# Two more of the weight-block sums of a Strassen-like up-projection by accumulating DMA, and VectorE's splits ahead of its combinations

## The chip, the cores and the metric

The kernel runs on one core of one Trainium2 chip. Its time is the device time of that core in microseconds; before the change it is 2354.52 us in the median of 3 runs (2354.06 to 2355.02). TensorE (PE) multiplies, VectorE (DVE) and ScalarE (ACT) work element by element, GpSimd (POOL) does the same more slowly and issues DMAs of its own queue (q0), SyncE (SP) issues most of the weight loads (q1).

## The reference

Two blocks follow each other on 512 tokens of width 1024. The first has two layers (a gated recurrence, then sparse attention), each with a feed-forward part; the second has a gated feed-forward part, an indexed attention with a pooling branch, and another gated feed-forward part. The change touches only the two gated feed-forward parts of the second block:

```python
def swiglu(x, w_gate, w_up, w_down):
    return (jax.nn.silu(x @ w_gate) * (x @ w_up)) @ w_down

# second_block
x = x + 0.5 * swiglu(rms_norm(x, ffn1_norm[l]), ffn1_w_gate[l], ffn1_w_up[l], ffn1_w_down[l])
...
x = x + 0.5 * swiglu(rms_norm(x, ffn2_norm[l]), ffn2_w_gate[l], ffn2_w_up[l], ffn2_w_down[l])
```

The width of the hidden part is 2816, all numbers are float32.

## The kernel before

Every weight tile of 128x1024 is split in two: ACT makes a high part (`w_hi`, a copy rounded for the multiplier), DVE the rest (`w_lo` = raw - high), and PE adds three products (high by high, high by low, low by high). A tile with its two parts is a unit; `scalar_split` and `vector_split` make them, the semaphores `w_high` and `w_low` tell of them.

The hidden width is done in 11 groups of 256 columns. In the two passes `ffn_c` and `ffn_d` groups 0 and 1 are done plainly and the 9 groups from 2 to 10 by a scheme after Strassen and Winograd: gate weights and up weights, each in two halves of the inner dimension, form a 2x2 block matrix (a11, a12 of the gate, a21, a22 of the up weights), the activations another one (features `b..` and their differences `t1` to `t4`), and seven products stand for eight. The order on every engine is p5, p1, p7, p6, p2, p4, p3 (the table `PRODUCTS`). Each product is one unit: 24 matmuls of 256 columns into a PSUM bank named X, Y, Z or W.

The weights of p5, p6 and p3 are sums built one after the other in one buffer, the chain: s1 = a21 + a22 for p5, s2 = s1 + a11 for p6, s4 = s2 + a12 for p3 (the signs are in the features and the combinations). Another buffer, third, holds a11 + a21 for p7. Loads by SP bring the opening block of chain and third and the plain blocks a11, a12, a22. POOL adds a22 to the chain and a21 to third by a DMA that reads the block from memory again and accumulates into the buffer (`gpsimd_sums`, line 3094). DVE makes the other two sums from the loaded blocks (`summed`, line 2598), as soon as the `w_lo` of the product before has read the buffer. The buffers exist twice, for odd and even groups.

There are three pairs of `w_hi` and `w_lo`, so unit n+3 is split when PE has finished unit n. ACT's order is written out in `scalar_fast_up`: the `w_hi` of n+3, then for p1 a copy of bank X to `u2`, for p3 the silu of the gate. DVE's order is in `vector_fast_up`: it waits for PE to finish unit n, does that unit's combinations (for p6: `u2` at line 2611, `u3` at 2613, `up1` at 2615; for p2 `gate0`; for p4 `up0`; for p3 `gate1`, `gate2` and `scaled` at 2625 to 2628), then `split(n + 3)`, which is the `w_lo` and behind it a sum where one is due. PE (`tensor_fast_up`) waits ahead of p2 for ACT's copy, ahead of p4 for `u3`, ahead of p3 for `up1`, since these products add into banks that have to be read first.

```python
        elif not opens:
            pe.wait_ge(*K["up_part"].at((tag, g, "up1" if product == "p3" else "u3")))
```

Of the kernel before, what the change touches and what calls it, by code (L numbers as in the profile page):

```python
# [8 lines left out]
ALU = mybir.AluOpType  # L9
# [13 lines left out]
SPL = 2  # L23
# [101 lines left out]
hg_key hg_total gated_g rotated_q rotated_k pool_step  # L125
silu hid_high
mod_rows mod_rows_kept squares_by_vector final_step hid_scaled pool_mean
first_copied up_part w_sum feature_raw feature_made
""".split()


# [326 lines left out]
PLAIN_GROUPS = 2  # L458
# [11 lines left out]
LAST_READ = {"chain": "p3", "third": "p7", "a11": "p1", "a12": "p2", "a22": "p4"}  # L470


SUMMED_AFTER = {"p5": "p6", "p6": "p3"}
ADDED = {"p6": "a11", "p3": "a12"}


def fast_order():
    return [(g, p) for g in range(PLAIN_GROUPS, UP_GROUPS) for p in PRODUCTS]

# [1 line left out]
def fast_slot(g, name):  # L481
    return ("chain", "third", "a11", "a12", "a22").index(name) + (0 if g % 2 else 5)
# [51 lines left out]
def raw_free(K, e, key, before):  # L534

    if type(key) is tuple and key[1] == PLAIN_GROUPS:
        e.wait_ge(*K["unit_multiplied"].at(K.unit[key[0], 0] - 1))
    if type(before) is tuple:
        tag, g, name = before
        e.wait_ge(*K["w_low"].at(K.unit[tag, g, LAST_READ[name]]))  # L540
        for product, added in ADDED.items():
            if added == name:
                e.wait_ge(*K["w_sum"].at((tag, g, PRODUCTS[product][0])))
    elif before is not None:
        e.wait_ge(*w_low(K, before))

# [535 lines left out]
def tensor_fast_up(K, tag, emptied):  # L1082

    pe, ps = K.pe, K.ps
    for g, product in fast_order():
        u, (_, feature, role) = K.unit[tag, g, product], PRODUCTS[product]
        bank, opens = fast_bank(tag, g, role), product in OPENING
        if g < PLAIN_GROUPS + 2:
            emptied(g - 2)
        elif opens:  # L1090
            pe.wait_ge(*K["up_part"].at((tag, g - 2, FREED_BY[role])))
        if product == "p2":
            pe.wait_ge(*K["first_copied"].at((tag, g)))
        elif not opens:
            pe.wait_ge(*K["up_part"].at((tag, g, "up1" if product == "p3" else "u3")))
        if feature.startswith("t"):
            pe.wait_ge(*K["h_low"].at((tag, feature)))
        pe.wait_ge(*K["w_low"].at(u))
        hi, lo = K.hi(u), K.lo(u)
        for kt in range(4):  # L1100
            m_hi, m_lo = K.moving(feature, kt)
            for f in range(2):
                out, w = ps[:, bank, f * 256:f * 256 + 256], slice(kt * 256 + f * P, kt * 256 + (f + 1) * P)
                K.nc.tensor.matmul(out, hi[:, w], m_hi, start=opens and kt == f == 0, stop=False, skip_group_check=True)  # L1104
                K.nc.tensor.matmul(out, hi[:, w], m_lo, start=False, stop=False, skip_group_check=True)  # L1105
                ins = K.nc.tensor.matmul(out, lo[:, w], m_hi, start=False, stop=kt == 3, skip_group_check=True)  # L1106
        ins.then_inc(*K["unit_multiplied"].up(u))
# [437 lines left out]
def scalar_split(K, u):  # L1545
    if u >= len(K.units):
        return
    act = K.act
    width, fast = K.units[u]
    if fast is not None and fast[2] in SUMMED_AFTER.values():  # L1550
        act.wait_ge(*K["w_sum"].at((*fast[:2], PRODUCTS[fast[2]][0])))
    elif fast is not None and fast[2] in WEIGHTS_IN:
        act.wait_ge(*K.sum_landed[sum_signal(fast[1], WEIGHTS_IN[fast[2]])].at((*fast[:2], PRODUCTS[fast[2]][0])))
    else:
        act.wait_ge(*K.raw_landed[K.raw_slot(u)].at(u if fast is None else (*fast[:2], PRODUCTS[fast[2]][0])))
    if K.slot_before[u] is not None:
        act.wait_ge(*K["unit_multiplied"].at(K.slot_before[u]))
    K.nc.scalar.activation(K.half(K.hi(u), width), K.half(K.raw(u), width), ACT.Copy) \  # L1558
        .then_inc(*K["w_high"].up(u))
# [251 lines left out]
def scalar_features(K, tag, u):  # L1811

    before = PLAIN_BEFORE[tag]
    if 3 <= u < 5:
        for kt in range(4 * (u - 3), 4 * (u - 3) + 4):
            K.act.wait_ge(*K["x_new"].at((before, kt)))
            K.nc.scalar.activation(K.features_raw[:, kt, :], K.xT[:, kt, :], ACT.Copy, scale=K.plain_gain[before][:, kt:kt + 1]) \
                .then_inc(*K["feature_raw"].up((tag, kt)))
    for name in {5: ("t1",), 6: ("t3", "t2"), 7: ("t4",)}.get(u, ()):
        K.act.wait_ge(*K["feature_made"].at((tag, name)))  # L1820
        K.nc.scalar.activation(K.feat[name][:, :, 0, :], K.feat_raw[name][:, :, 1, :], ACT.Copy).then_inc(*K["h_high"].up((tag, name)))


def scalar_fast_up(K, tag):
# [364 lines left out]
def vector_split(K, u):  # L2189
    if u >= len(K.units):  # L2190
        return
    dve = K.dve
    dve.wait_ge(*K["w_high"].at(u))
    width = K.units[u][0]
    hi = K.half(K.hi(u), width).bitcast(F32)
    K.nc.vector.tensor_tensor(K.half(K.lo(u), width), K.half(K.raw(u), width), hi, ALU.subtract) \  # L2196
        .then_inc(*K["w_low"].up(u))
# [336 lines left out]
def vector_features(K, tag, u):  # L2534

    nc, dve, raw = K.nc, K.dve, K.features_raw
    early, late = slice(0, 256), slice(256, 512)
    if u in (4, 5):
        for kt in range(4 * u - 16, 4 * u - 12):
            dve.wait_ge(*K["feature_raw"].at((tag, kt)))  # L2540

    def made(name, a, b):
        nc.vector.tensor_tensor(K.feat_raw[name][:, :, 1, :], a, b, ALU.subtract).then_inc(*K["feature_made"].up((tag, name)))

    def low(name):
        dve.wait_ge(*K["h_high"].at((tag, name)))
        nc.vector.tensor_tensor(K.feat[name][:, :, 1, :], K.feat_raw[name][:, :, 1, :], K.feat[name][:, :, 0, :].bitcast(F32), ALU.subtract) \
            .then_inc(*K["h_low"].up((tag, name)))

    if u == 4:  # L2550
        made("t1", raw[:, 0:4, early], raw[:, 0:4, late])
    elif u == 5:
        made("t3", raw[:, 0:4, late], raw[:, 4:8, late])
        dve.wait_ge(*K["feature_made"].at((tag, "t3")))
        made("t2", raw[:, 0:4, early], K.feat_raw["t3"][:, :, 1, :])
        low("t1")
    elif u == 6:
        dve.wait_ge(*K["feature_made"].at((tag, "t2")))
        made("t4", raw[:, 4:8, early], K.feat_raw["t2"][:, :, 1, :])
        low("t3")  # L2560
    elif u == 7:
        dve.wait_ge(*K["h_high"].at((tag, "t2")))
        low("t2")
        low("t4")


def vector_fast_up(K, tag):
# [14 lines left out]
        dve.wait_ge(*part(g, "scaled"))  # L2582
        nc.vector.tensor_tensor(two(g), two(g), gate_buf[:, :, :], ALU.mult).then_inc(*K["hid_gated"].up((tag, g)))

    def split(n):

        if n < len(order) + SPL:
            vector_split(K, first + n)
        summed(n)

    def summed(n):

        if n < len(order) and order[n][1] in SUMMED_AFTER:
            g, product = order[n][0], SUMMED_AFTER[order[n][1]]
            chain, block = K.w_raw[fast_slot(g, "chain")][:, :], ADDED[product]
            dve.wait_ge(*K["w_low"].at(first + n))
            dve.wait_ge(*K.raw_landed[fast_slot(g, block)].at((tag, g, block)))
            nc.vector.tensor_tensor(chain, chain, K.w_raw[fast_slot(g, block)][:, :], ALU.add)                 .then_inc(*K["w_sum"].up((tag, g, PRODUCTS[product][0])))

    order = fast_order()  # L2600
    summed(0)
    split(2)
    for n, (g, product) in enumerate(order):
        if product == "p5" and g > PLAIN_GROUPS:
            gated(g - 1)
        elif product == "p7" and before == "ffn_b" and g - PLAIN_GROUPS < KD:
            vector_final_x(K, g - PLAIN_GROUPS)
# [16 lines left out]
        elif product == "p3":  # L2624
# [1 line left out]
            dve.wait_ge(*part(g, "gate1"))  # L2626
            nc.vector.tensor_tensor(gate_buf[:, :, late], gate_buf[:, :, late], over(late, 256), ALU.mult).then_inc(*made(g, "gate2"))
            nc.vector.tensor_tensor(two(g), two(g), over(slice(0, S), S), ALU.mult).then_inc(*made(g, "scaled"))
        split(n + 3)
        if g == UP_GROUPS - 1 and product in ("p4", "p3"):  # L2630
            vector_hid_low(K, tag, int(product == "p3"))
    gated(UP_GROUPS - 1)
# [455 lines left out]
def gpsimd_sums(K, tag):  # L3088

    def add(g, name, block, after, value):  # L3090
        slot = fast_slot(g, after)
        K.pool.wait_ge(*value)
        out = K.w_raw[slot][:, :].rearrange("p (kk c) -> p kk c", kk=4)
        K.nc.gpsimd.dma_start(out, K.blocks[tag, g, block], accum_op=ALU.add).then_inc(*K.sum_landed[sum_signal(g, after)].up((tag, g, name), 16))  # L3094

    def landed(g, name):
        return K.raw_landed[fast_slot(g, name)].at((tag, g, name))

    def first(g):
        add(g, "s1", "a22", "chain", landed(g, "chain"))  # L3100

    def third(g):
        add(g, "s3", "a21", "third", landed(g, "third"))

    for g in range(PLAIN_GROUPS, UP_GROUPS):
        first(g)
        third(g)


def gpsimd_squares(K, tag):  # L3110
# [299 lines left out]
```

## Time and profile before

| | |
|---|---|
| time, median of 3 runs | 2354.52 us (2354.06 to 2355.02) |
| the profiled execution | 2354.06 us, its span 2352.8 us |
| PE, DVE, ACT, POOL busy | 98%, 60%, 41%, 22% of the span |
| fast groups of `ffn_c` | from 1469 to 1663 us of the span |
| fast groups of `ffn_d` | from 2036 to 2229 us |
| read from memory | 271.82 MB |

A row of a timeline begins with its start in us from the start of the span and its duration; in brackets stands how long the engine was idle before it and what ended that. Line numbers are those of the kernel before. Matmuls overlap in the records: one of 256 columns takes 0.28 us from start to end, and the next starts 0.12 us after it.

### The profile page before, as it was taken

The numbers are of one execution on the slowest core, as the hardware profiler recorded it, in microseconds if no ns is written. First come the engines' busy times: TensorE is split into PE (matmuls) and PEld (weight loads), VectorE is DVE, ScalarE is ACT, GpSimd is POOL, SyncE is SP. The second block draws the span as 40 slices with busy tenths as digits, with TensorE's granted clock in tenths as the row PEclk, the third lists the DMA queues.
The fourth block names the chain that finished last, engine by engine and source line by source line (L and its number), as shares of the span: only waits on it lengthen the run. The fifth ranks groups of instructions, "written<-read, shape, count | busy, mean of one in ns | idle before, by whom it ended". The sixth has DMA issues, their size and how long they took to land.

```text
span 2352.8 us, 30674 instructions
## 1 busy us (share of the span) xinstructions
PE 2305.4 (98%) x12379; PEld 1937.9 (82%) x12379; DVE 1405.6 (60%) x1977; ACT 974.6 (41%) x1440; POOL 512.4 (22%) x511
## 2 busy tenths in 40 slices
PE   7999999999999999999999999999999999999999
PEld 5888877888787877777888888999888778799987
DVE  6555765555324446726455335898555984688844
ACT  4322345544223448733233235444344363444432
POOL 0111523445002038810000010010010771011000
PEclk9999999999999999999999999999999999999999
DMA  8664035656223210022332325775233212677332
GB/s 297 189 197 152 1 106 164 194 181 194 93 95 108 90 57 1 1 63 81 101 97 90 104 93 161 170 182 142 81 106 93 81 36 72 179 185 183 91 98 81
DMA packets 196707, 275.93 MB, mean 117 GB/s; under 512 B 14601, under 2 KB 138054, under 8 KB 196566
## 3 DMA queue, kind: packets, MB, share of 16 engines
q1 hardware_dynamic: 164628, 210.36, 28.4%
q0 software_dynamic: 31632, 63.41, 11.4%
q8 instruction: 98, 1.61, 0.3%
q14 instruction: 43, 0.35, 0.0%
q10 hardware_dynamic: 306, 0.19, 0.0%
HBM read 271.82 MB, written 2.10 MB: 116 GB/s over the span
## 4 chain that ended last, share of the span: by engine, by line
PE 86%; DVE 7%; POOL 3%; issue 2%; ACT 1%; DMA 1%; ACTq 0%; SPq 0%; POOLq 0%; DVEq 0%
PE ps L708 63%; PE ps L1104 5%; PE ps L1106 5%; PE ps L1105 5%; DVE w_lo L2196 1%; DVE dsa_mask L2904 1%; POOL hg_k L3180 1%; PE ps L1230 1%; POOL nsa_p L3270 1%; PE ps L1246 1%; DVE small L2902 1%; PE ps L680 1%; DVE h_lo L2293 1%; PE ps L1220 0%; PE ps L1219 0%
## 5 line engine op out<-in xcount | busy, mean ns | idle before, releaser
L2196 DVE TENSOR_TENSOR w_lo<-w_raw,w_hi 128x1024 fp32r<-128x1024 f32 (+1 forms) x412 | 511.3, 1241 | 772.5 <-ACT w_hi L1558 772.0
L1558 ACT ACTIVATE w_hi<-w_raw 128x1024 fp32r<-128x1024 f32 (+1 forms) x418 | 438.3, 1049 | 1031.2 <-PE ps L708 836.1
L708 PE MATMUL ps<-h_hi,w_hi 128*128 128x512 f32 x1352 | 532.9, 394 | 3.8 <-DVE w_lo L2196 2.3
L708 PE MATMUL ps<-h_lo,w_hi 128*128 128x512 f32 x1352 | 526.8, 390 | 0.0
L708 PE MATMUL ps<-h_hi,w_lo 128*128 128x512 f32 x1352 | 526.6, 389 | 0.0
L708 PEld LDWEIGHTS ps<-h_hi,w_hi 128*128 128x128 f32 x1352 | 253.3, 187 | 69.7 <-DVE w_lo L2196 7.5
L708 PEld LDWEIGHTS ps<-h_hi,w_lo 128*128 128x128 f32 x1352 | 253.3, 187 | 53.8
L708 PEld LDWEIGHTS ps<-h_lo,w_hi 128*128 128x128 f32 x1352 | 253.4, 187 | 53.4 <-issue 1.7
L1104 PE MATMUL ps<-feat_t,w_hi 128*128 128x256 f32 x576 | 164.9, 286 | 9.9 <-DVE w_lo L2196 9.9
L1105 PE MATMUL ps<-feat_t,w_hi 128*128 128x256 f32 x576 | 164.6, 286 | 0.0
L1106 PE MATMUL ps<-feat_t,w_lo 128*128 128x256 f32 x576 | 164.5, 286 | 0.0
L708 PE MATMUL ps<-hid_hi,w_hi 128*128 128x512 f32 x352 | 138.2, 393 | 0.0
L708 PE MATMUL ps<-hid_lo,w_hi 128*128 128x512 f32 x352 | 137.1, 389 | 0.0
L708 PE MATMUL ps<-hid_hi,w_lo 128*128 128x512 f32 x352 | 137.0, 389 | 0.0
L3094 POOL DMA_DIRECT2D w_raw<-in_ffn_w_up x36 | 46.9, 1568 | 386.6 <-DMA w_raw<-in_ffn_w_up 386.6
L1104 PE MATMUL ps<-h_hi,w_hi 128*128 128x256 f32 x432 | 122.3, 283 | 0.0
L1106 PE MATMUL ps<-h_hi,w_lo 128*128 128x256 f32 x432 | 122.3, 283 | 0.0
L1105 PE MATMUL ps<-h_lo,w_hi 128*128 128x256 f32 x432 | 122.3, 283 | 0.0
L1104 PEld LDWEIGHTS ps<-feat_t,w_hi 128*128 128x128 f32 x576 | 112.3, 195 | 10.3 <-issue 10.2
L1105 PEld LDWEIGHTS ps<-feat_t,w_hi 128*128 128x128 f32 x576 | 112.2, 195 | 0.1
L1106 PEld LDWEIGHTS ps<-feat_t,w_lo 128*128 128x128 f32 x576 | 112.1, 195 | 0.0
L708 PE MATMUL ps<-ring_hi,w_hi 128*128 128x512 f32 x264 | 103.1, 390 | 1.5 <-DVE ring_lo L2638 1.5
(440 smaller groups left out, 4157.7 us busy)
## 6 DMA issues: line engine op xcount, KB each, us to landing
w_raw<-in_ffn_w_up SPq DMA_DIRECT2D x192, 256.0 KB, 3.1
w_raw<-in_ffn_w_down SPq DMA_DIRECT2D x176, 256.0 KB, 2.9
m_raw<-in_ada_w POOLq DMA_DIRECT2D x80, 512.0 KB, 4.5
w_raw<-in_ffn_w_gate SPq DMA_DIRECT2D x54, 512.0 KB, 5.6
w_raw<-in_ffn_w_up SPq DMA_DIRECT2D x36, 512.0 KB, 3.8
w_raw<-in_ffn_w_up POOLq DMA_DIRECT2D x36, 512.0 KB, 8.1
w_raw<-in_hg_w_in SPq DMA_DIRECT2D x64, 256.0 KB, 3.0
w_raw<-in_nsa_w_in SPq DMA_DIRECT2D x40, 256.0 KB, 2.9
```

Of the source, the lines that this page charges most:

```text
L680: K.nc.tensor.matmul(K.ps[:, norm_bank(tag), :], K.ones, src[:, :], start=start, stop=kt == order[-1]) \
L708: ins = K.nc.tensor.matmul(out, lhsT, rhs, start=start, stop=stop)
L1104: K.nc.tensor.matmul(out, hi[:, w], m_hi, start=opens and kt == f == 0, stop=False, skip_group_check=True)
L1105: K.nc.tensor.matmul(out, hi[:, w], m_lo, start=False, stop=False, skip_group_check=True)
L1106: ins = K.nc.tensor.matmul(out, lo[:, w], m_hi, start=False, stop=kt == 3, skip_group_check=True)
L1230: ins = nc.tensor.transpose(K.ps[:, bank, n * P:(n + 1) * P], K.n_p[u % 3][:, at:at + P], K.ident)
L1246: ins = nc.tensor.matmul(K.ps[own_rows(u), OUT_BANK, k * P:S], K.nv[:, k, 64 * i + 256 * br:64 * i + 256 * br + 64], K.n_pT[u % 2][:, KEY_ ...
L1558: K.nc.scalar.activation(K.half(K.hi(u), width), K.half(K.raw(u), width), ACT.Copy) \
L2196: K.nc.vector.tensor_tensor(K.half(K.lo(u), width), K.half(K.raw(u), width), hi, ALU.subtract) \
L2293: nc.vector.scalar_tensor_tensor(lo, t, bias(kt), hi, ALU.add, ALU.subtract).then_inc(*K["h_low"].up((h_tag, kt)))
L2902: nc.vector.max(mx8, m).then_inc(*K["topk_max"].up((t, n)))
L3094: K.nc.gpsimd.dma_start(out, K.blocks[tag, g, block], accum_op=ALU.add).then_inc(*K.sum_landed[sum_signal(g, after)].up((tag, g, name), 16))
```

## The change

The sums for p6 and p3 are no longer made by DVE but by two more accumulating DMAs of POOL (second, a11 into the chain once p5's `w_lo` is made, and fourth, a12 once p6's `w_lo` is made). POOL's order is now second(g), first(g+1), fourth(g), third(g+1). ACT waits for those DMAs where it waited for DVE's sums (`WEIGHTS_IN` holds both chain products), and SP no longer waits for DVE's sums before it loads a11 and a12 again. DVE's `w_lo` of unit n+3 is put ahead of the combinations of unit n. The features' semaphores get names of their own.

```diff
-SUMMED_AFTER = {"p5": "p6", "p6": "p3"}
-ADDED = {"p6": "a11", "p3": "a12"}
@@ raw_free
         e.wait_ge(*K["w_low"].at(K.unit[tag, g, LAST_READ[name]]))
-        for product, added in ADDED.items():
-            if added == name:
-                e.wait_ge(*K["w_sum"].at((tag, g, PRODUCTS[product][0])))
@@ scalar_split
-    if fast is not None and fast[2] in SUMMED_AFTER.values():
-        act.wait_ge(*K["w_sum"].at((*fast[:2], PRODUCTS[fast[2]][0])))
-    elif fast is not None and fast[2] in WEIGHTS_IN:
+    if fast is not None and fast[2] in WEIGHTS_IN:
         act.wait_ge(*K.sum_landed[sum_signal(fast[1], WEIGHTS_IN[fast[2]])].at((*fast[:2], PRODUCTS[fast[2]][0])))
@@ vector_fast_up
     order = fast_order()
-    summed(0)
-    split(2)
+    vector_split(K, first + 2)
     for n, (g, product) in enumerate(order):
+        if n + 3 < len(order) + SPL:
+            vector_split(K, first + n + 3)
         if product == "p5" and g > PLAIN_GROUPS:
             gated(g - 1)
...
             nc.vector.tensor_tensor(two(g), two(g), over(slice(0, S), S), ALU.mult).then_inc(*made(g, "scaled"))
-        split(n + 3)
@@ gpsimd_sums
+    def second(g):
+        add(g, "s2", "a11", "chain", K["w_low"].at(K.unit[tag, g, "p5"]))
+
+    def fourth(g):
+        add(g, "s4", "a12", "chain", K["w_low"].at(K.unit[tag, g, "p6"]))
+
+    first(PLAIN_GROUPS)
+    third(PLAIN_GROUPS)
     for g in range(PLAIN_GROUPS, UP_GROUPS):
-        first(g)
-        third(g)
+        second(g)
+        if g + 1 < UP_GROUPS:
+            first(g + 1)
+        fourth(g)
+        if g + 1 < UP_GROUPS:
+            third(g + 1)
```

DVE around p6 of a group in the middle of a pass. `w_raw_158` is the buffer of a22 (unit p4), `w_raw_53` the chain (here unit p3), `xT` is work of the norm before that rides along at p7, and the three rows from `u_164` on are `u2`, `u3` and `up1`. Before:

```order
L2355 SCALAR_TENSOR_TENSOR xT<-xT,vecs,rstd_first_of_two 128x512
L2196 TENSOR_TENSOR w_lo_59<-w_raw_158,w_hi_57 128x1024
L2611 TENSOR_TENSOR u_164<-ps,u_164 128x512
L2613 TENSOR_TENSOR hid<-u_164,ps 128x2x256
L2615 TENSOR_TENSOR hid<-hid,ps 128x2x256
L2196 TENSOR_TENSOR w_lo_60<-w_raw_53,w_hi_58 128x1024
```

Now:

```order
L2187 TENSOR_TENSOR w_lo_59<-w_raw_158,w_hi_57 128x1024
L2346 SCALAR_TENSOR_TENSOR xT<-xT,vecs,rstd_first_of_two 128x512
L2187 TENSOR_TENSOR w_lo_60<-w_raw_53,w_hi_58 128x1024
L2588 TENSOR_TENSOR u_164<-ps,u_164 128x512
L2590 TENSOR_TENSOR hid<-u_164,ps 128x2x256
L2592 TENSOR_TENSOR hid<-hid,ps 128x2x256
```

The `w_lo` of p3, which reads the chain, has moved from behind `u2`, `u3` and `up1` to ahead of them.

POOL at the start of a pass's fast groups, where `w_raw_159` is the chain and `w_raw_160` third of the even groups, `w_raw_53` and `w_raw_54` those of the odd ones. Before:

```order
L3094 DMA w_raw_159<-in_ffn_w_up 128x4x256
L3094 DMA w_raw_160<-in_ffn_w_up 128x4x256
L3094 DMA w_raw_53<-in_ffn_w_up 128x4x256
L3094 DMA w_raw_54<-in_ffn_w_up 128x4x256
```

Now:

```order
L3070 DMA w_raw_159<-in_ffn_w_up 128x4x256
L3070 DMA w_raw_160<-in_ffn_w_up 128x4x256
L3070 DMA w_raw_159<-in_ffn_w_gate 128x4x256
L3070 DMA w_raw_53<-in_ffn_w_up 128x4x256
L3070 DMA w_raw_159<-in_ffn_w_gate 128x4x256
L3070 DMA w_raw_54<-in_ffn_w_up 128x4x256
```

Ahead of each DMA for the next group now stands one that adds a gate block to this group's chain.

## Rows read from the trace of the kernel before

**Rows 1.** The page's part on busy time: busy us, share, instructions.

```profile
PE 2305.4 (98%) x12379; PEld 1937.9 (82%) x12379; DVE 1405.6 (60%) x1977; ACT 974.6 (41%) x1440; POOL 512.4 (22%) x511
```

**Rows 2.** Waits of TensorE: us in total, times, longest.

```profile
PE ps L1104 <- DVE w_lo L2196: 9.9, 2, 5.0
```

**Rows 3.** DVE in order of time, at the first fast group.

```profile
1477.52 1.22 DVE L2598 TENSOR_TENSOR w_raw<-w_raw,w_raw 128x1024 f32<-128x1024 f32 x1
1478.65 1.22 DVE L2196 TENSOR_TENSOR w_lo<-w_raw,w_hi 128x1024 fp32r<-128x1024 f32 x1
```

**Rows 4.** TensorE in order of time: p7 there, later p2 and p4.

```profile
1480.02 0.55 PE L1104 MATMUL ps<-feat_t,w_hi 128*128 128x256 f32 x1 [4.95 <-DVE w_lo L2196]
...
1507.83 0.28 PE L1104 MATMUL ps<-h_hi,w_hi 128*128 128x256 f32 x1
...
1510.70 0.28 PE L1104 MATMUL ps<-feat_t,w_hi 128*128 128x256 f32 x1
```

**Rows 5.** Busy time of the engines in one steady group.

```profile
core 0: us, PE busy (x) PEld busy (x) DVE busy (x) ACT busy (x) POOL busy (x), PEclk, DMA share, GB/s
1508.03:1528.18 20.15, 20.15 (x170) 20.15 (x169) 18.16 (x19) 8.98 (x9) 2.59 (x2) 1.00 0.79 183
```

**Rows 6.** DVE in order of time, in the same group.

```profile
1508.03 0.69 DVE L2611 TENSOR_TENSOR u<-ps,u 128x512 f32<-128x512 f32 x1 [0.43 <-PE ps L1106]
1508.75 0.69 DVE L2613 TENSOR_TENSOR hid<-u,ps 128x512 f32<-128x512 f32 x1
...
1510.08 1.22 DVE L2196 TENSOR_TENSOR w_lo<-w_raw,w_hi 128x1024 fp32r<-128x1024 f32 x1
1511.22 0.68 DVE L2621 TENSOR_TENSOR gate_buf<-ps,rstd_ffn_b 128x512 f32<-128x512 f32 x1
1512.06 1.23 DVE L2196 TENSOR_TENSOR w_lo<-w_raw,w_hi 128x1024 fp32r<-128x1024 f32 x1 [0.16 <-ACT w_hi L1558]
1513.32 1.22 DVE L2598 TENSOR_TENSOR w_raw<-w_raw,w_raw 128x1024 f32<-128x1024 f32 x1
...
1516.67 0.69 DVE L2625 TENSOR_TENSOR gate_buf<-ps,u 128x512 f32<-128x512 f32 x1 [0.39 <-PE ps L1106]
```

**Rows 7.** Line 3094, the accumulating DMAs: ns min/median/max, waits, landings.

```profile
L3094 POOL DMA_DIRECT2D w_raw<-in_ffn_w_up x36: 1274/1608/1862, 1449.7 to 2185.1; - x36
...
  DMA w_raw<-in_ffn_w_up: 386.6, 18
...
DMA to landing us min/median/max: 6.0/8.1/12.4
```

**Rows 8.** DMA: queues at 1508.03:1548.35, POOL's issues there, at 1616.2, at 1515.3.

```profile
q1 hardware_dynamic: 5298, 5.26, 45.5%
q0 software_dynamic: 2112, 2.10, 32.6%
...
w_raw<-in_ffn_w_up POOLq DMA_DIRECT2D x4, 512.0 KB, 9.5
...
w_raw<-in_ffn_w_up POOLq DMA_DIRECT2D x1, 512.0 KB, 6.0
...
w_raw<-in_ffn_w_up POOLq DMA_DIRECT2D x1, 512.0 KB, 8.0
```

**Rows 9.** ACT in order of time, in the same group.

```profile
1510.96 1.06 ACT L1558 ACTIVATE w_hi<-w_raw 128x1024 fp32r<-128x1024 f32 x1 [1.82 <-PE ps L1106]
...
1516.72 1.06 ACT L1558 ACTIVATE w_hi<-w_raw 128x1024 fp32r<-128x1024 f32 x1 [1.82 <-PE ps L1106]
1518.12 1.06 ACT L1830 ACTIVATE gate_buf<-gate_buf 128x1024 f32<-128x1024 f32 x1 [0.33 <-DVE gate_buf L2627]
1519.61 1.06 ACT L1558 ACTIVATE w_hi<-w_raw 128x1024 fp32r<-128x1024 f32 x1 [0.43 <-PE ps L1106]
```

**Rows 10.** Busy time and granted clock behind the two gaps, columns as above.

```profile
1480.00:1484.00 4.00, 3.98 (x19) 4.00 (x19) 3.96 (x4) 1.26 (x2) 0.00 (x0) 0.50 0.81 258
...
2047.40:2051.00 3.60, 3.58 (x17) 3.60 (x18) 3.52 (x3) 1.26 (x2) 0.00 (x0) 0.53 0.90 288
```

More of the change, by code:

```diff
@@ L127 @@
 mod_rows mod_rows_kept squares_by_vector final_step hid_scaled pool_mean
-first_copied up_part w_sum feature_raw feature_made
+first_copied up_part feature_raw feature_made feature_high feature_low
 """.split()
@@ L1096, in tensor_fast_up @@
         if feature.startswith("t"):
-            pe.wait_ge(*K["h_low"].at((tag, feature)))
+            pe.wait_ge(*K["feature_low"].at((tag, feature)))
         pe.wait_ge(*K["w_low"].at(u))
@@ L1820, in scalar_features @@
         K.act.wait_ge(*K["feature_made"].at((tag, name)))
-        K.nc.scalar.activation(K.feat[name][:, :, 0, :], K.feat_raw[name][:, :, 1, :], ACT.Copy).then_inc(*K["h_high"].up((tag, name)))
+        K.nc.scalar.activation(K.feat[name][:, :, 0, :], K.feat_raw[name][:, :, 1, :], ACT.Copy).then_inc(*K["feature_high"].up((tag, name)))
 def scalar_fast_up(K, tag):
@@ L2545, in low @@
     def low(name):
-        dve.wait_ge(*K["h_high"].at((tag, name)))
+        dve.wait_ge(*K["feature_high"].at((tag, name)))
         nc.vector.tensor_tensor(K.feat[name][:, :, 1, :], K.feat_raw[name][:, :, 1, :], K.feat[name][:, :, 0, :].bitcast(F32), ALU.subtract) \
-            .then_inc(*K["h_low"].up((tag, name)))
+            .then_inc(*K["feature_low"].up((tag, name)))
     if u == 4:
@@ L2561, in vector_features @@
     elif u == 7:
-        dve.wait_ge(*K["h_high"].at((tag, "t2")))
+        dve.wait_ge(*K["feature_high"].at((tag, "t2")))
         low("t2")
@@ L2583, in gated @@
         nc.vector.tensor_tensor(two(g), two(g), gate_buf[:, :, :], ALU.mult).then_inc(*K["hid_gated"].up((tag, g)))
[L2585 to L2598, printed above, removed]
     order = fast_order()
-    summed(0)
-    split(2)
+    vector_split(K, first + 2)
     for n, (g, product) in enumerate(order):
+        if n + 3 < len(order) + SPL:
+            vector_split(K, first + n + 3)
         if product == "p5" and g > PLAIN_GROUPS:
```

## The prediction

> **What bounds the kernel now.** I read the page's busy shares first, then TensorE's waits, then one steady group of the fast up-projections in the timelines of VectorE (DVE), ScalarE (ACT) and TensorE (PE), then the DMA views. PE is busy 98% of the span [rows 1]: whatever keeps it fed costs nothing, and whatever makes it wait is paid in full. Of the instructions that the change touches, PE waits for one kind only, a `w_lo`, twice, 4.95 us each time, at p7 of the first fast group of each of the two passes [rows 2 to 4]. In a steady group PE never stops: 20.15 us for seven products, DVE busy 18.16 of them, the DMA engines 79% [rows 5]. So 2.88 us per product is the beat. Two margins inside it matter. First, p4 may start only after u3: p2 starts at 1507.83 and p4 at 1510.70 [rows 4], while u2 starts at 1508.03, u3 at 1508.75, and u3 ends at 1509.44 [rows 6]. With the 0.2 us between the end of a DVE instruction and the matmul that waited for it (the `w_lo` of 1478.65 holds DVE for 1.14, PE starts at 1480.02, rows 3, 4), p4 could start at 1509.65; the margin is 1.05 us. Second, the sums are made on DVE right behind the `w_lo` that frees the buffer (1512.06, then the sum at 1513.32, 1.22 us, rows 6), so ACT's high part of a sum never waits long for data.
>
> **The change, part by part.** Durations are of the profiled execution (2354.06 us with a span of 2352.8), which is 0.5 us under the median of the runs.
>
> *DVE loses 36 sums* of 1.22 us [rows 6], 44 us of busy time. In the steady groups that is worth nothing, since PE does not wait for DVE there. At the first fast group of each pass it is worth something: the order was sum (1477.52), `w_lo` of p7 (1478.65), PE at 1480.02 [rows 3, 4]. Without the sum, p7 starts 1.13 us earlier: 2 x 1.13 = -2.3 us.
>
> *POOL gets 36 more accumulating DMAs.* Each costs POOL about 1.3 to 1.9 us of issue and lands 6.0 to 12.4 us after its issue starts, 8.1 in the median [rows 7]. The median mixes two kinds, since POOL issues them in pairs (36 of them, with 18 waits ahead, rows 7): the first of a pair lands after 6.0 us where SP loads nothing beside it (1616 us) and after 8.0 us in the steady stretch (1515 us) [rows 8]. In the new order the DMAs that matter (a11 for p6, a12 for p3) are the first of their pairs. The a12 one is issued behind the `w_lo` of p6, 2 us ahead of SP's loads into the slots that p2 and p4 give back, so it meets part of that traffic. I take L = 7.3, nearer to the loaded row, and keep 6.0 and 8.1 as ends. SP no longer waits for the old sums before it reloads a11 and a12; worth nothing, since no wait of PE in this stage is for data [rows 2].
>
> *DVE's order turns round.* `w_lo` of unit n+3 now stands ahead of the combinations of unit n. It waits for ACT's `w_hi` of n+3, and for p3 that waits for the a12 DMA. So behind this `w_lo` are queued u2, u3 and up1, and PE's p4 waits for u3. This joins a DMA latency to a margin of 1.05 us. Counted from the end of p3 of the group before (E = 0: ACT's `w_hi` of the next p7 starts at 1516.72, rows 9):
> - ACT's `w_hi` of p7 starts at 0, DVE's `w_lo` of p7 at 1.10 (as from 1510.96 to 1512.06, rows 6, 9) and holds DVE for 1.14 (the next DVE start behind the one at 1510.08 is 1.14 later, rows 6), so gate1 starts at 2.24 where it used to start at once. From gate1 to ACT's silu pass 1.45 us (1516.67 to 1518.12), silu takes 1.06 [rows 6, 9]: it ends at 4.75.
> - ACT's `w_hi` of p6 is queued behind silu. It used to start at 2.89 (1519.61, rows 9); it starts at 4.78. `w_lo` of p6 starts 1.10 later, takes 1.23, ends 7.11; the hand-over to POOL is not in the trace for this pair, I take 0.1: the a12 DMA is issued at 7.2.
> - It lands at 7.2 + L. `w_hi` of p3 (1.10 to the `w_lo`), `w_lo` of p3 (1.14 to the next), u2 and u3 (0.72 each), 0.2 to the matmul: p4 starts at 11.1 + L.
> - PE alone would start it at -0.2 + 5 x 2.88 = 14.2.
> So PE stands L - 3.1 in each group: 4.2 us at 7.3, 2.9 at 6.0, 5.0 at 8.1. The next `w_lo` of p5, and with it the a11 DMA, comes right behind u3 and up1, while p4 and p3 still run: issued some 1.8 us after p4's start, it lands at 1.8 + L = 9.1, and ACT takes up p6's `w_hi` at 2 x 2.88 + 0.2 + 4.78 = 10.7. So it doesn't add while L is under 8.9. In the first fast group the silu is early and p7 is late; I take 0.6 less there. Sum: 16 x 4.2 + 2 x 3.6 = 74.4 us.
>
> *The clock.* After each of the two 4.95 us gaps the granted clock is about 0.5 (1.2 GHz): 19 matmuls start in 4.00 us and 17 in 3.60 us, where at 0.12 us apart 33 and 30 would [rows 10]; that is 14 and 13 times 0.12, 1.7 and 1.6 us lost per gap. For stalls of 3 to 4.5 us in this stage there is no row. Bounds: 0 and 1.7 per stall. At 4.2 us, near the gap that is there, I take 1.3: 18 x 1.3 = 23.4 us. PE's slower stretch falls on p4 and p3, behind which the next round starts, so it is paid.
>
> *The traffic.* Per group the two queues use 45.5% and 32.6% of 20.16 us [rows 8], 9.2 and 6.6 us. Doubling the second gives 22.3 us of DMA time, more than the old beat, less than a beat of 20.16 + 4.2 + 1.3 = 25.7. It fits, at 87%.
>
> *New signals' names* for the features change nothing that any engine waits for: 0.
>
> Sum: 2354.1 - 2.3 + 74.4 + 23.4 = 2449.6, so 2450 us.
>
> A rule that bears on L: the Trainium skill, "DMA: Bandwidth & Descriptors", section "Anatomy of one DMA — SWDGE (gpsimd) path", fits 2.0 us plus bytes over 436,000 per us for a DMA issued by GpSimd, which is 3.2 us for 512 KB, an estimate. The trace's shortest accumulating one is 6.0 us, so here the trace decides; with 3.2 us the transfer would be hidden, and the time that of rival 1, 2373 us.
>
> **Rivals.**
> 1. *The transfer is hidden and only the order costs.* If L were under some 4.3 us, `w_hi` of p3 would start at p6's end as before, then 1.10 + 1.14 + 1.44 + 0.2 = 3.9 us to p4, which PE wants after 2.67 (1508.03 to 1510.70): 1.2 us per group, no clock loss, 18 x 1.2 - 2.3 = +19, 2373 us. For it: POOL issues each DMA alone and early. Against it: 36 landings, none under 6.0.
> 2. *The transfers crowd each other.* 22.3 us of DMA time must fit around waits. If the a12 DMA comes second behind another transfer, it takes like the second of a pair, around 9.5 (the median of four in the steady stretch, rows 8): stall 6.4, and 0.6 more for the a11 DMA, 16 x 7.0 + 2 x 5.8 = 124, clock 18 x 1.7 = 31, 2354.1 - 2.3 + 155 = 2507 us. For it: 79% busy already. Against: POOL's order puts the needed DMA first, and the longer beat makes room.
> 3. *Faster: DVE was the hidden limit.* DVE is busy 90% of a steady group; 2.3 us per group go. If u3 still came in time, by a w_lo of p3 that doesn't wait, only the first groups' gap would move: -2.3, and -3.3 if a gap of 3.8 us no longer lowers the clock, 2348.5 us. It decides where a12 lands before p6 ends (L under 3.1) and the order costs less than the margin of 1.05; the rows have neither.
> 4. *The change doesn't bring its order about in time* (u3 not behind the late `w_lo` in most groups): 2352 to 2356.
>
> **How the numbers follow.** Forecast 0.69, rival 1 0.10, rival 2 0.14, rival 3 0.04, rival 4 0.03. The forecast's own ends: L = 6.0 without clock loss, 16 x 2.9 + 2 x 2.3 - 2.3 = +49, 2403; L = 8.1 with the full clock loss, 16 x 5.0 + 2 x 4.4 - 2.3 + 31 = +118, 2472. Adding rival 2 up to where its L is near 9 gives 2400 to 2498; rival 1 and below stay outside. A measurement of this kernel can tell 0.2% (4.7 us) from no change. Slower by that: 0.69 + 0.10 + 0.14 = 0.93; faster 0.04, same 0.03.
>
> **What would show it.** Right: TensorE waits some 18 times at the first matmul of p4 for DVE's `hid` (u3), 3 to 5 us each, and ahead of it DVE stands idle for ACT's `w_hi`, and ACT for a DMA into `w_raw`; a group lasts 24 to 27 us; the clock falls in many of them; the wait at the first p7 shrinks to 3.8 us; HBM reads rise by 36 x 0.52 = 19 MB. Rival 1 shows as 18 waits of 1.2 us with ACT waiting for PE. Rival 2 shows as landings over 9 us and waits for `w_lo` of p6 too. The forecast is wrong where PE does not wait at p4, or waits elsewhere for more than there.

## The result and the profile after

The changed kernel takes 2431.52 us in the median of 4 runs (2430.24 to 2441.02), against 2354.49 for the kernel before in the same comparison: a ratio of 1.0336 (95% interval 1.0309 to 1.0362), 77 us slower. I had forecast 2450, range 2400 to 2498. The profiled execution took 2434.98 us with a span of 2433.5, 80.9 us more than the profiled one of before; the sums below are made against that.

The page of the kernel after: busy time, memory traffic, and the chain of work that ended last, by line.

```profile
PE 2333.8 (96%) x12379; PEld 1961.4 (81%) x12379; DVE 1362.2 (56%) x1941; ACT 971.3 (40%) x1440; POOL 559.2 (23%) x547
...
HBM read 290.69 MB, written 2.10 MB: 120 GB/s over the span
...
PE ps L701 60%; DMA w_raw<-in_ffn_w_gate 5%; DVE w_lo L2187 3%; ACT w_hi L1549 2%; PE ps L1097 2%; PE ps L1099 2%; PE ps L1098 2%; DVE dsa_mask L2880 1%; POOL hg_k L3168 1%; PE ps L1223 1%; POOL nsa_p L3258 1%; PE ps L1239 1%; DVE small L2878 1%; DVE h_lo L2284 1%; PE ps L673 1%
```

DVE is down from 1405.6 to 1362.2 us [rows 1], the 44 us of the 36 sums. HBM reads are up by 290.69 - 271.82 = 18.9 MB. In the chain there now stands a DMA of a gate block into `w_raw`, 5% of the span: a transfer has come onto the path that sets the end. (PE's busy time is not comparable: a matmul counts 0.41 us behind the stall at 1543.44 and 0.28 at the full clock.)

The waits of TensorE after: us in total, times, longest.

```profile
PE ps L1097 <- DVE hid L2590: 53.6, 18, 3.9
...
PE ps L1097 <- DVE w_lo L2187: 7.6, 2, 3.8
```

Before, the only wait in this stage was the 9.9 us of [rows 2]; that is now 7.6, 3.8 each. New are 18 waits for `hid` of line 2590, which is `u3` (2613 before): one per fast group, 53.6 us, 3.0 each in the mean.

Where each one comes from can be read in one steady group (E = 0 at 1526.54), engine by engine, in order of time. ACT:

```profile
1526.54 1.06 ACT L1549 ACTIVATE w_hi<-w_raw 128x1024 fp32r<-128x1024 f32 x1 [1.82 <-PE ps L1099]
1530.22 1.06 ACT L1821 ACTIVATE gate_buf<-gate_buf 128x1024 f32<-128x1024 f32 x1 [2.62 <-DVE gate_buf L2604]
1531.19 2.18 ACT L1549 ACTIVATE w_hi<-w_raw 128x1024 fp32r<-128x1024 f32 x2
...
1539.67 1.06 ACT L1549 ACTIVATE w_hi<-w_raw 128x1024 fp32r<-128x1024 f32 x1 [3.43 <-DMA w_raw<-in_ffn_w_gate]
```

DVE:

```profile
1527.63 1.23 DVE L2187 TENSOR_TENSOR w_lo<-w_raw,w_hi 128x1024 fp32r<-128x1024 f32 x1 [1.05 <-ACT w_hi L1549]
1528.78 0.68 DVE L2602 TENSOR_TENSOR gate_buf<-ps,u 128x512 f32<-128x512 f32 x1
...
1532.26 1.22 DVE L2187 TENSOR_TENSOR w_lo<-w_raw,w_hi 128x1024 fp32r<-128x1024 f32 x1 [0.94 <-ACT w_hi L1549]
...
1540.84 1.22 DVE L2187 TENSOR_TENSOR w_lo<-w_raw,w_hi 128x1024 fp32r<-128x1024 f32 x1 [2.60 <-PE ps L1099]
1541.98 0.68 DVE L2588 TENSOR_TENSOR u<-ps,u 128x512 f32<-128x512 f32 x1
1542.70 0.69 DVE L2590 TENSOR_TENSOR hid<-u,ps 128x512 f32<-128x512 f32 x1
```

GpSimd's issues:

```profile
1533.78 1.28 POOL L3070 DMA_DIRECT2D w_raw<-in_ffn_w_gate  x1 [10.59 <-DVE w_lo L2187]
1534.53 1.85 POOL L3070 DMA_DIRECT2D w_raw<-in_ffn_w_up  x1
```

TensorE, from the last matmul of p2 to the first of the product after p4:

```profile
1540.56 0.28 PE L1099 MATMUL ps<-h_hi,w_lo 128*128 128x256 f32 x1
1543.44 0.44 PE L1097 MATMUL ps<-feat_t,w_hi 128*128 128x256 f32 x1 [2.60 <-DVE hid L2590]
...
1547.91 0.28 PE L1097 MATMUL ps<-h_hi,w_hi 128*128 128x256 f32 x1
```

Read it from the end. PE's p4 starts at 1543.44, held by `hid` (1542.70). `u2` and `u3` stand behind the `w_lo` of 1540.84 on DVE's queue, which waits for ACT's `w_hi` of 1539.67, and that `w_hi` waited 3.43 us for the DMA of the a12 block. (The row of the `w_lo` names PE as what ended its idle time, since p2 ended at nearly the same moment; in the code this `w_lo` waits for its `w_hi` alone, whose end is 1539.67 + 1.06 = 1540.73.) The DMA was issued at 1533.78, right behind the `w_lo` of p6 (1532.26), and landed 5.9 us later. Over the 18 groups the a12 block landed 5.9 to 6.3 us after its issue in fifteen, after 7.1 in one, and after 8.6 in the first fast group of each pass. In [rows 6] the same `u2` and `u3` start as soon as PE has finished p6, and nothing stands ahead of them. p4 wanted to start 0.12 us behind 1540.56, so it is 2.76 us late (the record shows 2.60 of them as idle).

What the late start costs beside itself stands in the windows: the whole group, and the stretch from p4's first matmul on.

```profile
core 0: us, PE busy (x) PEld busy (x) DVE busy (x) ACT busy (x) POOL busy (x), PEclk, DMA share, GB/s
1526.54:1551.05 24.51, 21.91 (x171) 21.71 (x170) 15.80 (x18) 8.86 (x10) 5.17 (x4) 0.93 0.89 192
...
1543.44:1546.88 3.44, 3.44 (x17) 3.44 (x17) 2.40 (x3) 0.00 (x0) 1.29 (x1) 0.53 1.03 293
```

The group takes 24.51 us where it took 20.15 [rows 5], 4.36 more. The granted clock over the 3.44 us behind the wait is 0.53, about half of full, 1.2 GHz in place of 2.4, as in [rows 10]. p4's 24 matmuls last from 1543.44 to 1547.91, 4.47 us for 2.88: the clock costs 1.59. So 2.76 + 1.59 = 4.35.

The queues of the DMA engines while the a12 transfer was on its way (1533.8 to 1539.7): packets, MB, share.

```profile
q0 software_dynamic: 528, 0.52, 62.2%
q1 hardware_dynamic: 128, 0.13, 7.0%
```

It had the engines nearly for itself: SP's loads (q1) took 7% of that time.

Who waited for the accumulating DMAs of the gate blocks, and the landings of all 72:

```profile
  ACT w_hi L1549: 68.7, 18
...
DMA to landing us min/median/max: 5.9/6.5/11.9
```

ACT waited 18 times, once per group, always for a12; a11 was never late.

The sum over all groups: 53.6 us of waits, 18 x 0.16 = 2.9 that the records don't show as idle, and -2.3 at the first p7. From 80.9 that leaves 26.7 us, 1.5 per stall, for the clock and whatever differs elsewhere.

### The profile page after: what moved, and what is told of

Read it like the earlier page. It is cut to its first block, busy times and chain, and to the rows that moved or that the text cites. A ratio compares the mean times of both kernels' runs of the same rounds, so it can differ in the third digit from the quotient of the medians.

```text
span 2433.5 us, 30607 instructions
## 1 busy us (share of the span) xinstructions
PE 2333.8 (96%) x12379; PEld 1961.4 (81%) x12379; DVE 1362.2 (56%) x1941; ACT 971.3 (40%) x1440; POOL 559.2 (23%) x547
## 3 DMA queue, kind: packets, MB, share of 16 engines
HBM read 290.69 MB, written 2.10 MB: 120 GB/s over the span
## 4 chain that ended last, share of the span: by engine, by line
PE 74%; DVE 10%; DMA 5%; ACT 4%; issue 3%; POOL 3%; ACTq 0%; SPq 0%; DVEq 0%; POOLq 0%
PE ps L701 60%; DMA w_raw<-in_ffn_w_gate 5%; DVE w_lo L2187 3%; ACT w_hi L1549 2%; PE ps L1097 2%; PE ps L1099 2%; PE ps L1098 2%; DVE dsa_mask L2880 1%; POOL hg_k L3168 1%; PE ps L1223 1%; POOL nsa_p L3258 1%; PE ps L1239 1%; DVE small L2878 1%; DVE h_lo L2284 1%; PE ps L673 1%
## 5 line engine op out<-in xcount | busy, mean ns | idle before, releaser
L1097 PE MATMUL ps<-feat_t,w_hi 128*128 128x256 f32 x576 | 178.7, 310 | 61.2 <-DVE hid L2590 53.6
L1097 PEld LDWEIGHTS ps<-feat_t,w_hi 128*128 128x128 f32 x576 | 123.7, 215 | 65.3 <-DVE hid L2590 57.2
L1099 PE MATMUL ps<-feat_t,w_lo 128*128 128x256 f32 x576 | 175.4, 305 | 0.0
L1098 PE MATMUL ps<-feat_t,w_hi 128*128 128x256 f32 x576 | 175.4, 304 | 0.0
L3070 POOL DMA_DIRECT2D w_raw<-in_ffn_w_gate x36 | 46.2, 1284 | 361.0 <-DVE w_lo L2187 361.0
L1098 PEld LDWEIGHTS ps<-feat_t,w_hi 128*128 128x128 f32 x576 | 123.9, 215 | 0.1
L1099 PEld LDWEIGHTS ps<-feat_t,w_lo 128*128 128x128 f32 x576 | 123.2, 214 | 0.0
```

## The experiments

**Which half of the change costs?** First the order alone, then the DMAs alone.

*e1_order_only*: the kernel before, DVE still makes the sums, but its split of unit n+3 goes ahead of the combinations.

```diff
     for n, (g, product) in enumerate(order):
+        split(n + 3)
...
-        split(n + 3)
```

> The kernel before with one part of the change: DVE's split (the w_lo of unit n+3, and a sum behind it where one is due) ahead of the combinations of unit n; both sums stay on DVE. My theory (p4 waits for u3, and u3 stands behind the w_lo of p3, which waits for ACT's w_hi): w_hi of p3 can start when PE ends p6, then 1.1 + 1.14 + 1.44 + 0.2 = 3.9 us to p4, which PE wants after 2.67: TensorE waits 18 times 1.2 us for DVE's hid at the first matmul of p4, +22 us, no clock loss, some 2376 us. Rival (the transfer alone is to blame, the order costs nothing by itself): no wait at p4, 2354 us.

Measured 2377.65 us (2375.76 to 2378.98), ratio 1.01 (1.0087 to 1.0113). The waits of TensorE in it:

```profile
PE ps L1104 <- DVE hid L2614: 17.8, 18, 1.0
PE ps L1104 <- DVE w_lo L2196: 9.9, 2, 4.9
```

One steady group in windows:

```profile
1502.00:1523.39 21.39, 20.40 (x170) 20.20 (x170) 18.15 (x20) 8.86 (x10) 2.59 (x2) 1.00 0.69 167
```

The beat is 21.39 us, 1.24 over that of before, with the clock at full: rival 1's 1.2 us per group exists, and a stall of 1.0 us costs no clock. Times 18 that is 22 us; 24.9 were measured in the profiled execution (2378.98), and the rest was not followed up.

*e2_dma_only*: the kernel after, with DVE's splits back behind the combinations.

```diff
-        if n + 3 < len(order) + SPL:
-            vector_split(K, first + n + 3)
         if product == "p5" and g > PLAIN_GROUPS:
...
+        if n + 3 < len(order) + SPL:
+            vector_split(K, first + n + 3)
```

> The changed kernel with DVE's old order (combinations of unit n first, then the w_lo of n+3); the four sums of a group stay accumulating DMAs. My theory: u3 no longer stands behind a wait for a DMA, the 18 waits at p4 go, and the a12 DMA (6.1 us from issue to landing) has time until PE ends p6; what stays is the wait at the first p7, 3.8 us, where before it was 4.95. 2350 to 2356 us, around 2352. If the landings take 7 to 8 us in this shorter beat, w_lo of p3 comes 0.6 to 1.8 us late in each group: 2360 to 2390 us, with waits of TensorE for w_lo. Rival (the transfers themselves are too much traffic for a beat of 20.16 us, 22 us of DMA time in it): a group lasts 22 us or more whatever the order, at least +33 us, 2388 us or more.

Measured 2366.76 us (2359.64 to 2376.53, 6 runs), ratio 1.0061 (1.0042 to 1.008): the expectation of about 2352 missed, and the rival's 2388 and more too. It lies in the 2360 to 2390 that the expectation gave for landings of 7 to 8 us, but not in the way named there: a `w_lo` came late in a few groups, not in each. The profiled run was one of the quickest, 2360.08. TensorE's waits in it:

```profile
PE ps L1097 <- DVE w_lo L2187: 14.3, 8, 3.8
```

The waits for `hid` are gone, the two at the first p7 are 3.8 each, and there are six others for a `w_lo`, 6.7 us together. The longest, 2.34 us at 2185.69, in ACT's and GpSimd's rows:

```profile
2183.23 2.95 ACT L1549 ACTIVATE w_hi<-w_raw 128x1024 fp32r<-128x1024 f32 x3 [7.78 <-DMA w_raw<-in_ffn_w_gate]
```

```profile
2174.69 1.28 POOL L3070 DMA_DIRECT2D w_raw<-in_ffn_w_gate  x1 [7.13 <-DVE w_lo L2187]
2175.44 1.85 POOL L3070 DMA_DIRECT2D w_raw<-in_ffn_w_up  x1
```

The a12 DMA of 2174.69 landed after 8.5 us, and ACT waited 7.78 for it. The queues in these 8.5 us (2174.7 to 2183.2):

```profile
q1 hardware_dynamic: 1079, 1.07, 49.2%
q0 software_dynamic: 625, 0.62, 45.4%
```

Beside it the loads of SP's queue q1 took half of the engines' time, against 7% in the group of the changed kernel shown above. With PE at its full beat the DMA share goes over 1, here in a group of 20.15 us:

```profile
1528.00:1548.15 20.15, 20.15 (x170) 20.15 (x170) 15.96 (x18) 9.21 (x10) 5.17 (x4) 1.00 1.07 233
```

Against 0.79 and 183 GB/s in [rows 5]. So the transfers do have a price of their own, about 6 us in this execution (-2.3, +6.7, and 1.6 for the clock after the stall at 2186). The other 7 us of the median stand in executions without a profile; their mean clock is 0.995 or 0.996 against 0.997, and where they wait is open.

**Is it the one `w_lo` of p3?** *e3_p3_behind*: the kernel after, only p3's split is put back behind p6's combinations.

```diff
-        if n + 3 < len(order) + SPL:
+        if product != "p6" and n + 3 < len(order) + SPL:
             vector_split(K, first + n + 3)
...
+        if product == "p6":
+            vector_split(K, first + n + 3)
```

> The changed kernel with one w_lo of the seven moved back: that of p3 stands behind the combinations of p6 again, the other six stay ahead. My theory (this one w_lo carries the whole wait at p4): as the kernel with DMA sums and the old order, 2350 to 2356 us, no wait at p4. Rival (it is the turned order in general: silu and w_hi of p6 late by 1.8 us, and with them the a12 DMA): the waits move to the w_lo of p3 and stay over 1 us per group, 2375 us or more.

Measured 2359.86 us (2357.03 to 2362.14, 8 runs), ratio 1.0025 (1.0015 to 1.0035); the expected 2350 to 2356 was some 4 us too low. TensorE's waits in this stage, and a steady group:

```profile
PE ps L1097 <- DVE w_lo L2187: 11.2, 6, 3.8
```

```profile
1528.00:1548.15 20.15, 20.15 (x170) 20.14 (x169) 15.90 (x18) 8.75 (x9) 5.17 (x4) 1.00 1.11 240
```

No wait for `hid` is left. Moving one of seven splits takes back 71.7 of the 77 us. The other six stand ahead of their combinations as in the changed kernel and cost nothing that shows. What remains are four late `w_lo`, 3.6 us, at a DMA share of 1.11. TensorE does not stall at p4 here, and the a12 block still lands 5.9 to 6.3 us after its issue in 13 of the 18 groups (8.1 at most), so the short landings of the changed kernel do not need its stalls.

**Does the stall follow the landing one for one?** *e5_a12_second*: the kernel after, GpSimd still waits for p6's `w_lo`, then issues the other transfer first and a12 second.

```diff
-        fourth(g)
         if g + 1 < UP_GROUPS:
+            K.pool.wait_ge(*K["w_low"].at(K.unit[tag, g, "p6"]))
             third(g + 1)
+        fourth(g)
```

> The changed kernel, with the a21 DMA for the next group's p7 held back until the w_lo of p6 and issued just ahead of the a12 DMA, in 8 of the 9 groups of each pass. The a12 DMA so starts 1.3 us later and lands behind another transfer. My theory (a group's wait at p4 is the a12 DMA's landing, less 3.1 us, one for one): the first of a pair lands 6.0 to 6.2 us after its issue, the second some 8 us after its own, so the a12 DMA lands 3.2 us later in 16 groups, up to 5 us where SP's loads are beside it. The waits for DVE's hid rise from 53.6 to 105 to 130 us, the time to 2480 to 2510 us. Rival (the a12 DMA is one of several things that end the wait, with slack behind it): the waits rise by less than half of that, under 2460 us.

Measured 2530.18 us (2528.59 to 2532.86), ratio 1.0746 (1.0729 to 1.0762), slower than expected. TensorE's waits, then ACT and GpSimd in a steady group:

```profile
PE ps L1097 <- DVE hid L2590: 139.7, 18, 9.5
```

```profile
1589.02 2.00 ACT L1549 ACTIVATE w_hi<-w_raw 128x1024 fp32r<-128x1024 f32 x2 [9.18 <-DMA w_raw<-in_ffn_w_gate]
```

```profile
1577.38 1.29 POOL L3070 DMA_DIRECT2D w_raw<-in_ffn_w_up  x1 [10.36 <-DVE w_lo L2187]
1578.13 1.85 POOL L3070 DMA_DIRECT2D w_raw<-in_ffn_w_gate  x1
```

The a12 block lands 10.9 us after its own issue and 11.6 after the first of the pair was issued, 5.7 later than in the changed kernel; over the 16 groups with the turned order it took 9.1 to 12.1 from its own issue. I had expected 3.2 us later, and 5 at most beside SP's loads. ACT's waits for these DMAs grow from 68.7 to 155.0 us, by 86.3; PE's for `hid` from 53.6 to 139.7, by 86.1. Every us of landing is a us of TensorE's waiting. The medians differ by 98.7 us, so 12.6 more are lost beside these waits. Behind the stall that ends at 1592.78 the granted clock is 0.50 over 3.44 us, lower than the 0.53 of the changed kernel; how much of the 12.6 that explains was not worked out.

**What does the clock cost?** *e4_filled_wait*: the kernel after, with 20 extra matmuls ahead of p4's wait in 16 of the 18 groups. They write into a bank that is read out already, and their result is thrown away.

```diff
+            if product == "p4" and g > PLAIN_GROUPS:
+                pe.wait_ge(*K["up_part"].at((tag, g - 1, "gate0")))
+                pe.wait_ge(*K["w_low"].at(u))
+                for k in range(FILL):
+                    K.nc.tensor.matmul(ps[:, fast_bank(tag, g - 1, "X"), 0:256], K.hi(u)[:, 0:P], K.h_hi[:, k % 4, 0:256],
+                                       start=True, stop=True, skip_group_check=True)
```

> The changed kernel, with 20 idle matmuls of 256 columns (2.4 us at 0.12 us each) ahead of p4's wait for u3 in 8 of the 9 fast groups of each pass, into a bank that the group before has given back; their result is thrown away. The wait of 2.7 to 3.4 us is then mostly work. Of the 80.9 us that the changed kernel is slower in its profiled execution, 53.6 - 2.3 are TensorE's waits, the other 27 to 29 us I put down to the granted clock after the waits. My theory: the clock stays at 1.00 in those groups, the waits count the same, time falls by 16/18 of 27 = 24 us, to 2405 to 2410 us. Rival (the 27 us are lost in longer chains of DVE, ACT and DMA, not in the clock): no change, 2430 us.

Measured 2411.8 us (2410.76 to 2417.54), ratio 1.0251 (1.0238 to 1.0264), 19.7 us under the changed kernel and 1.8 over the expected 2405 to 2410. TensorE there, in order of time:

```profile
1560.23 2.56 PE L1093 MATMUL ps<-h_hi,w_hi 128*128 128x256 f32 x20
1563.26 0.39 PE L1104 MATMUL ps<-feat_t,w_hi 128*128 128x256 f32 x1 [0.47 <-DVE hid L2597]
1563.48 0.28 PE L1105 MATMUL ps<-feat_t,w_hi 128*128 128x256 f32 x1
1563.60 0.28 PE L1106 MATMUL ps<-feat_t,w_lo 128*128 128x256 f32 x1
```

A stretch with the whole of this filled wait, columns as in the windows above:

```profile
1548.00:1575.00 27.00, 26.53 (x222) 26.33 (x221) 18.63 (x21) 10.75 (x11) 5.16 (x4) 1.00 0.99 208
```

With work in the wait, p4's matmuls follow each other at 0.12 us from the second one on, where those of the changed kernel were 0.21 apart. The granted clock is 1.00 over this stretch, and the mean of the run is 0.996, as before (0.985 in the changed kernel). The stall itself is still there. The medians differ by 1.2 us per filled group, the profiled executions by 23.9 us, 1.5 per group: the clock's part of the 77 us.

**Is one more sum by DMA free?** *e7_a11_only*: the kernel before in its old order, only the sum for p6 (a11) goes by DMA.

```diff
-SUMMED_AFTER = {"p5": "p6", "p6": "p3"}
-ADDED = {"p6": "a11", "p3": "a12"}
+SUMMED_AFTER = {"p6": "p3"}
+ADDED = {"p3": "a12"}
@@ gpsimd_sums
     for g in range(PLAIN_GROUPS, UP_GROUPS):
-        first(g)
-        third(g)
+        second(g)
+        if g + 1 < UP_GROUPS:
+            first(g + 1)
+            third(g + 1)
```

> The kernel before, with one of the two sums by DMA: a11 for p6 is added by POOL's DMA in all groups, a12 for p3 by DVE; DVE's order as before. Three accumulating DMAs a group instead of four: 9.2 + 3 x 3.3 = 19 us of DMA time in a beat of 20.16. My theory (the 6 to 13 us that the kernel with four DMAs and the old order is over the one before are landings that come late because the DMA engines are full, over 22 us of work per 20.16): there is no late w_lo but the one at the first p7, 3.8 us instead of 4.95, so 2350 to 2354 us, with little spread. Rival (any DMA between two w_lo's is too slow for this beat, whatever the traffic): waits for w_lo of p6 in many groups, 2358 us or more.

Measured 2353.0 us (2350.58 to 2354.78, 11 runs), ratio 0.9993 (0.9984 to 1.0001), as expected. TensorE's waits, and a steady group:

```profile
PE ps L1104 <- DVE w_lo L2196: 8.7, 3, 3.8
```

```profile
1528.00:1548.15 20.15, 20.15 (x170) 20.15 (x169) 17.11 (x19) 8.97 (x10) 3.88 (x3) 1.00 0.97 213
```

At a DMA share of 0.97 hardly anything is late: two waits of 3.8 at the first p7 and one of about 1.1. So half of the extra traffic is free, and also worth nothing but the 2.3 us at the start of the passes.

**A kernel that beats both.** What the profile of before does show as lost are the two gaps of 4.95 us at the first p7 [rows 2 to 4] with their slow clock [rows 10]. *e6_early_start* goes for them alone: the kernel before, but in the first fast group of each pass the two sums are made by DMA, and the splits of its units 2, 3 and 4 are put ahead of the last plain group's combinations on ACT. DVE does those of units 3 and 4 there and that of unit 2 a little earlier, among the features, and a piece of norm work that rode along at p7 of that group rides along at p4. All other groups keep DVE's sums and the old order.

```diff
@@ ACT, end of the last plain group's four units
+        if tag in FAST and g == PLAIN_GROUPS - 1:
+            for n in (2, 3, 4):
+                scalar_split(K, K.unit[tag, PLAIN_GROUPS, "p5"] + n)
@@ summed
-        if n < len(order) and order[n][1] in SUMMED_AFTER:
+        if n < len(order) and order[n][1] in SUMMED_AFTER and order[n][0] > PLAIN_GROUPS:
@@ gpsimd_sums
+    add(g0, "s2", "a11", "chain", K["w_low"].at(K.unit[tag, g0, "p5"]))
+    first(g0 + 1)
+    third(g0 + 1)
+    add(g0, "s4", "a12", "chain", K["w_low"].at(K.unit[tag, g0, "p6"]))
```

> A version meant to beat both, from the kernel before: the sums of the nine groups stay as they were except in the first fast group of each pass, where a11 and a12 are added by DMA (there is little other traffic then), and the splits of p7, p6 and p2 of that group stand ahead of the last plain group's scaling and silu on ACT and DVE. My theory (the 4.95 us at the first p7 are only DVE's and ACT's queue of plain work ahead of that w_lo, and the 1.6 us behind it are the clock): w_lo of p7 is made 4 us earlier, the wait falls to under 0.5 us, the clock stays at 1.00; 2 x (4.95 + 1.6 - 0.5) = 12 us less, 2341 to 2344 us. Rival (the work put off makes the next wait: u3 or the w_lo of p2 or p4 come late by as much): 2350 us or more, with the waits at p2 or p4.

Measured 2346.17 us (2344.35 to 2348.32, 5 runs), ratio 0.9964 (0.9951 to 0.9976): 0.36% faster than the kernel before. TensorE's waits in these passes, and what is left of them in ACT's and GpSimd's rows:

```profile
PE ps L1104 <- DVE w_lo L2198: 2.9, 2, 2.1
```

```profile
1484.88 2.96 ACT L1558 ACTIVATE w_hi<-w_raw 128x1024 fp32r<-128x1024 f32 x3 [4.24 <-DMA w_raw<-in_ffn_w_gate]
```

```profile
1476.42 1.29 POOL L3098 DMA_DIRECT2D w_raw<-in_ffn_w_gate  x1 [5.86 <-DVE w_lo L2198]
```

The two gaps of 4.95 us are gone; in their place p3 of the first group waits 0.8 and 2.1 us, since its a12 block, issued at 1476.42, lands at 1484.88 (8.4 us; 9.8 in the second pass). Behind the wait of 2.1 us, which ends at 2048.95, the granted clock is 0.62 over 3.45 us. The 2.9 us of waits and this slower stretch are of the size by which the run missed the expected 2341 to 2344, but no run takes them away.

## Why the prediction came out as it did

- *What bounds*: right. PE is the bound, and its only new waits are the ones named; e1 and e5 show that each us of lateness at `u3` above the margin is a us that PE waits, and e5 that the time grows by somewhat more.
- *The new wait*: right, by its place, number and mechanism. The prediction's sequence counted from E ran: gate1 2.24, silu's end 4.75, `w_hi` of p6 4.78, `w_lo` of p6 over at 7.11, issue 7.2, p4 at 11.1 + L. The trace has 2.24, 4.74, 4.65 (two in a row from there), 6.94, 7.24, and 16.90, that is 11.0 + 5.9. e3 shows that this one `w_lo` is the cause.
- *The size of L*: this step failed. I took 7.3, nearer to the loaded row of 8.0 than to the 6.0 of [rows 8]; fifteen of the 18 groups have 5.9 to 6.3, and the mean late start of 3.1 us (56.5 over 18) by L - 3.1 gives 6.2. The row at 6.0 was the right neighbour. The reason I gave for the higher value held in its timing and not in its effect: SP issued a load 2.0 us behind the a12 DMA (at 1535.79), but up to the landing its queue took 7% of the engines' time. In the first fast group of each pass it was otherwise: L was 8.6, above my 7.3, and the stall of 3.4 us came near my 3.6 by luck, since the 0.6 us that I took off there were too little. The stalls came to 53.6 us in the records, 56.5 with what these don't show, and not 74.4.
- *That one L serves for all groups*: wrong. The same a12 DMA took 5.9 to 8.6 us in the changed kernel, up to 8.7 in e2 and up to 8.1 in e3. The long ones go with SP's loads beside them: q1 had 49% of the engines' time at 8.5 us (e2) and 48% at 8.6 (first fast group of the changed kernel), against 7% at 5.9. It is not the stalls that make the room, as e3 shows; what decides which transfer meets the loads is open.
- *The a11 DMA*: right, never late in the changed kernel.
- *The clock*: right as a mechanism, a little small in size. 1.3 us per stall forecast, 1.59 in the row above, 1.5 in the mean; e4 gives back 1.2 to 1.5 per filled group. That the clock falls at a stall of 2.8 us too, which the trace of before could not show, held; its larger size made up for some 3 us of the error in L: 53.6 + 2.9 + 26.7 = 83 against 74.4 + 23.4 = 98. The two errors together leave the forecast of 2450 some 18 us too high.
- *DVE's 36 sums*: right, -2.3 us at the first p7 (9.9 to 7.6) and nothing else.
- *The traffic*: fits, as said: a DMA share of 0.89 at the longer beat, 87% forecast.
- *Rivals*. Rival 1's price was right and is what e1 measured, but its condition (L under 4.3) never came. Rival 2 needed a12 second in its pair; e5 made it so and got 2530, more than the 2507 that I had worked out from 9.5 us for a landing, since it was 10.9 in the group shown. Rival 3 falls: without the late `w_lo` (e3) no gain appears, DVE was not a hidden limit. Rival 4 falls: `u3` stood behind the late `w_lo` in all 18 groups. The landing of 3.2 us that was estimated from a page of the Trainium skill, "DMA: Bandwidth & Descriptors", section "Anatomy of one DMA — SWDGE (gpsimd) path", does not occur here: the shortest of 72 is 5.9.

Order alone costs 24 us, the DMAs alone 6 to 13, both together 77. They are not a sum: the order puts `u3` behind a `w_lo`, and the DMA makes this `w_lo` late.

## What to carry to other kernels

When work is moved from an engine to a DMA, look at what stands in program order behind the instruction that consumes the DMA's result; if the bottleneck engine waits for any of that, the DMA's latency is paid in full, minus the margin, each time round; here the slower clock behind each stall came on top. A reorder that is cheap and a transfer that is nearly free can be dear together, so price them together along one timeline. Free time on an engine that nobody waits for is worth nothing: what gained here was two gaps of 5 us, taken away alone.

## What the hardware showed that I had not expected

- Behind a stall of TensorE of 2.8 us the granted clock was 0.53 over 3.4 us, and behind one of 2.1 us in e6 0.62 over 3.45 us; behind one of 1.4 us in e2 (it ends at 2162.43) and those of 1.0 us in e1 it was 1.00. Keeping TensorE busy with matmuls whose result is thrown away gave 20 us back.
- An accumulating DMA of 512 KB landed 5.9 to 6.3 us after its issue in most groups as the first of a pair, 8.5 and 8.6 as the first where SP's loads took half of the engines' time beside it, and 9.1 to 12.1 as the second (e5).
- The DMA share of a stretch, as the profile gives it, can go over 1 (1.07 and 1.11). The kernel that adds one DMA a group (0.97) shows one late block, those that add two show four and six. The share alone did not say which transfer would be late.
